# Modulation products in four column strips of TensorE, K chunks dealt to the strips

**Profiler page.** How to read it: one execution, slowest core, us unless ns; L and a number is a source line. 1 busy time by engine, 2 the same in 40 slices (tenths; PEclk the granted TensorE clock), 3 DMA queues, 4 the chain that set the end, 5 groups by cost and what they waited for, 6 DMA issues and landing times.

```text
span 3520.0 us, 52286 instructions
## 1 busy us (share of the span) xinstructions
PE 3158.6 (90%) x20664; PEld 2683.3 (76%) x20664; DVE 1710.6 (49%) x2707; ACT 1276.6 (36%) x2131; POOL 682.0 (19%) x622
## 2 busy tenths in 40 slices
PE   8999899999889889879889899899878979987898
PEld 1435399798368768768768789899768979976898
DVE  0214354553264575675665445464455535446454
ACT  0112243443244444444444234353224425422342
POOL 0000000000046446445546200000260000016000
PEclk9999999999889989989989999999979989997899
DMA  9110244545510020010010034434213434431243
GB/s 356 48 72 1 96 149 160 206 176 190 195 72 1 1 73 1 2 72 1 24 49 1 25 125 171 185 144 163 112 72 114 159 137 173 155 125 72 96 176 111
DMA packets 29739, 375.14 MB, mean 107 GB/s; under 512 B 3184, under 2 KB 4464, under 8 KB 4592
## 3 DMA queue, kind: packets, MB, share of 16 engines
q1 hardware_dynamic: 29552, 372.53, 28.7%
HBM read 371.47 MB, written 1.05 MB: 106 GB/s over the span
## 4 chain that ended last, share of the span: by engine, by line
PE 48%; issue 33%; DVE 8%; POOL 4%; DVEq 3%; ACT 3%; POOLq 1%; DMA 0%; ACTq 0%; PEldq 0%
PE bank L470 45%; DVE arena L1788 2%; POOL arena L1524 2%; PE bank L824 2%; DVEq L1772 1%; DVE arena L1848 1%; POOLq L1523 1%; DVEq L1790 1%; ACT arena L1041 1%; POOL arena L1522 1%; DVE alibi L1873 1%; DVE arena L1786 0%; DVEq L1901 0%; POOL arena L1489 0%; ACT arena L1281 0%
## 5 line engine op out<-in xcount | busy, mean ns | idle before, releaser
L470 PE MATMUL bank<-u_parts,ffn_arena 128*128 128x256 f32 x7392 | 904.8, 286 | 29.2 <-DVE u_parts L1580 22.4
L470 PEld LDWEIGHTS bank<-u_parts,ffn_arena 128*128 128x128 f32 x7392 | 901.8, 194 | 33.8 <-DVE u_parts L1580 18.1
L1041 ACT ACTIVATE arena<-bank 128x512 f32<-128x512 f32 (+3 forms) x573 | 324.1, 583 | 743.1 <-PE bank L470 333.5
L470 PE MATMUL bank<-arena 128*128 128x128 f32 (+5 forms) x4112 | 560.7, 294 | 27.5 <-ACT arena L1041 22.7
L470 PEld LDWEIGHTS bank<-arena 128*128 128x128 f32 (+2 forms) x4112 | 499.0, 194 | 79.8 <-issue 43.2
L470 PE MATMUL bank<-ffn_arena 128*128 128x256 f32 x3696 | 449.8, 285 | 13.2 <-DVE ffn_arena L1704 13.2
L470 PEld LDWEIGHTS bank<-ffn_arena 128*128 128x128 f32 x3696 | 448.4, 194 | 14.6 <-issue 8.5
L1684 DVE TENSOR_TENSOR ffn_arena<-ring,ffn_arena 128x1024 fp32r<-128x1024 f32 x308 | 363.0, 1222 | 71.1 <-ACT ffn_arena L1136 70.3
L1489 POOL TENSOR_TENSOR arena<-arena,con 128x512 f32<-128x512 f32 x224 | 286.9, 1304 | 295.4 <-PE bank L470 193.7
L1136 ACT ACTIVATE ffn_arena<-ring 128x1024 fp32r<-128x1024 f32 x308 | 307.2, 1049 | 87.8 <-DVE h L1654 70.1
L1679 DVE TENSOR_TENSOR ffn_arena<-ring,ffn_arena 128x704 fp32r<-128x704 f32 x224 | 189.8, 889 | 223.2 <-ACT ffn_arena L1133 223.2
(11 more groups left out here) (232 smaller groups left out, 3201.2 us busy)
## 6 DMA issues: line engine op xcount, KB each, us to landing
ring<-panels SPq DMA_DIRECT2D x136, 2048.0 KB, 8.2
ring<-downs SPq DMA_DIRECT2D x56, 1408.0 KB, 6.0
h<-h_in SPq DMA_DIRECT2D x1, 2048.0 KB, 24.6
con<-consts SPq DMA_DIRECT2D x1, 1472.0 KB, 20.2
alibi<-slopes SPq DMA_DIRECT2D x1, 1024.0 KB, 8.2
out<-h SPq DMA_DIRECT2D x1, 1024.0 KB, 4.8
par<-params SPq DMA_DIRECT2D x1, 461.5 KB, 3.2
lpar<-lparams SPq DMA_DIRECT2D x2, 191.5 KB, 5.4
```

The source lines that it names most:

```text
L470: return pe.matmul(o, w, x, start=first, stop=last)
L1041: return act.activation(o, i, ACT.Copy, scale=scale)
```

**Old kernel.**

| what | value |
|---|---|
| time, median of 3 runs | 3522.06 us (3521.21 to 3522.16) |
| span of the profiled execution | 3520.0 us |
| TensorE matmul busy | 3158.6 us (90%), 20664 records |
| TensorE weight load busy | 2683.3 us (76%) |
| VectorE, ScalarE, GpSimd busy | 1710.6, 1276.6, 682.0 us |
| HBM read | 371.47 MB, 106 GB/s over the span |

**Reference program.**

```python
mod_lat = jnp.split((jax.nn.silu(c) @ w_mod[i] + b_mod[i])[:, None, :], N_MOD, axis=-1)
mod_ctx = jnp.split(jax.nn.silu(c_ctx) @ w_mod[i] + b_mod[i], N_MOD, axis=-1)
u_ctx = modulate(h_ctx, mod_ctx[0], mod_ctx[1])      # h * (1 + scale) + shift
u_lat = modulate(h_lat, mod_lat[0], mod_lat[1])
```

**Modification.** The conditioning tile becomes 32 columns wide, with columns 2 to 31 zero. K chunk `k` goes to column strip `k % 4` and sums in partitions 32 (k % 4) onward, so each bank holds four partial sums of two K chunks each. ScalarE copies all 128 partitions. `turn_rows` becomes a product of 128 x 128 row values with a 0/1 table `pick` of two columns, which turns the rows and adds the four partial sums. The compiler's scratch for dynamic transfers is set to 1024.

```diff
-        cond = sb("cond", [P, DC, 2])
+        cond = sb("cond", [P, DC, 32])
...
-        mod_rows = Carve()(N_MOD * D)[0:2]
-        early_rows = alibi.rearrange("p h q -> p (h q)")[0:2]
+        mod_rows = Carve()(N_MOD * D)
+        early_rows = alibi.rearrange("p h q -> p (h q)")
...
                     for k in range(DC):
-                        last = mm(bank[0:2, 3 + slot, :], cond[:, k, :], w[:, k, :], k == 0, k == DC - 1)
+                        strip = slice(32 * (k % 4), 32 * (k % 4) + 32)
+                        last = mm(bank[strip, 3 + slot, :], cond[:, k, :], w[:, k, :], k < 4, k >= 4)
...
-                    last = pe.transpose(bank[:, 7, 2 * m:2 * m + 2], rows_at(l, m * P, P), ident[0:2, 0:2])
+                    last = mm(bank[:, 7, 2 * m:2 * m + 2], rows_at(l, m * P, P), pick, True, True)
...
-            pe.wait_ge(s["cond_ready"], 1)
+            pe.wait_ge(s["cond_ready"], 2)
...
-            act.activation(cond[:], cvec, ACT.Silu).then_inc(s["cond_ready"], 1)
+            act.activation(cond[:, :, 0:2], cvec, ACT.Silu).then_inc(s["cond_ready"], 1)
...
-                    copy(rows_at(l, (first + i) * 512, 512), bank[0:2, 3 + i % SLOTS, :]).then_inc(s["mod_copied"], 1)
+                    copy(rows_at(l, (first + i) * 512, 512), bank[:, 3 + i % SLOTS, :]).then_inc(s["mod_copied"], 1)
...
+            dve.memset(cond[:, :, 2:32], 0.0).then_inc(s["cond_ready"], 1)
...
+    c = {"pick": (t[:, None] % 32 == np.arange(2)[None, :]) * 1.0, ...}
...
-    nc = bacc.Bacc("TRN2", target_bir_lowering=False, num_devices=1)
+    nc = bacc.Bacc("TRN2", target_bir_lowering=False, num_devices=1, dynamic_dma_scratch_size=1024)
```

More of the change, by code:

```diff
@@ L82 @@
 CONSTS = [("ones", P), ("ones64", P), ("tri", 2 * P), ("ident", P), ("level", 2 * LEVELS * P),
-          ("rope_cos", SEQ), ("rope_sin", SEQ)]
+          ("rope_cos", SEQ), ("rope_sin", SEQ), ("pick", 2)]
 def columns(table):
@@ L255, in build @@
         level = const("level", 2, LEVELS, P)
-        rope_cos, rope_sin = const("rope_cos"), const("rope_sin")
+        rope_cos, rope_sin, pick = const("rope_cos"), const("rope_sin"), const("pick")
         b_mod = param("b_mod", DEPTH, MB)
@@ L2087, in constants @@
     t = np.arange(P)
-    c = {"ones": np.ones((P, P)), "ident": np.eye(P), "ones64": (t[:, None] // 64 == t[None, :] // 64) * 1.0}
+    c = {"pick": (t[:, None] % 32 == np.arange(2)[None, :]) * 1.0, "ones": np.ones((P, P)), "ident": np.eye(P), "ones64": (t[:, None] // 64 == t[None, :] // 64) * 1.0}
     c["tri"] = np.concatenate([t[:, None] <= t[None, :], t[:, None] >= t[None, :]], 1) * 1.0
```

**Estimate beforehand.** TensorE paced the panels before; with strips side by side, transfers at about 430 GB/s, 4.9 us per 2 MB panel, would bound them. Gains 18 + 30 + 4.5 - 6 - 4 = 42 us gave 3480 us, range 3463 to 3512.

**Effect.** Faster: a run takes 0.76% less time than it did.

| what | before | after |
|---|---|---|
| time, median of 4 runs | 3522.11 us (3521.21 to 3523.22) | 3496.94 us (3494.24 to 3500.08) |
| ratio, 95% interval | | 0.9924, [0.9912, 0.9937] |
| span of the profiled execution | 3520.0 us | 3497.8 us |

The kernel is 25 us, 0.76%, faster. The profiled execution after took 3499.55 us by the timer, so its trace shows 22.2 us of the gain; the other 3 us are the spread of the four runs.

A forecast was written before the change was run, and what follows sets the result against it.

The forecast's parts named there:

- the likeliest case of 3480: Whole kernel: time predicted at 3480 us, a gain of 42 us; faster by over 0.2% given 0.79.
- Strips overlap at least 1.8 times: Modulation panels: products in different strips at 1.8 times the old rate, 3.9 us a panel, under its 4.9 us load.
- The start ends with the transfers near 63 us: First ten panels: 25 MB at 430 GB/s, ending about 63 us instead of 81, a gain of 18.
- The nine panels of the third normalization end near 902 us, a gain of 30: Third normalization: three panels loaded ahead, six need 29 us of transfer from about 869 us; end near 902, not 932.7.
- The panel before a variance gives 3.5 and 1 us: Single panel before a variance: no longer covers 3.3 us of squares; gains about 3.5 us, 1 at the first normalization.
- A turn becomes two passes, so 2.6 and 3.5 us are added: Turns on the path: 65 ns each becomes two passes, adding 2.6 us for the 40 and 3.5 for the 48.
- A lower clock costs the products after the waits 4 us: Products after transfer waits: TensorE may be granted a lower clock, an estimated loss of 4 us.
- The way to the other side, strips one after another and 3530 us: Panels: strips share one stream, stay at 7 us, turns and wider loads cost more; about 3530 us; slower by over 0.2%: 0.12.

**Why the prediction was right, and where it was mis-sized.**

The time moved the way that was forecast and lay in the range, 3496.9 us in 3463 to 3512, but 17 us above the likeliest case of 3480. The main cause of the gain is that products in four column strips run side by side: a panel's 16 records (two for each of its eight float32 products) take 1.92 us instead of 7.03. Dealing the chunks to the strips, with little else changed, was worth 52 us with the new turn (3549.3 us with every chunk over the whole array, 3496.9 dealt) and 55 us with the old transpose (3526.1 with all chunks in one strip, 3470.9 dealt; the latter kernel leaves out three of the four partial sums). The main cost is the new turn: 25 us in the kernel without dealing (3524.0 to 3549.3), 26 us in the kernel with it (3470.9 to 3496.9). The kernel before, timed anew beside these runs, took 3522.1 to 3524.0 us, so differences between them are good to about 2 us.

**Strips overlap at least 1.8 times.** Right; they overlap 3.7 times (7.03 over 1.92). The Trainium skill, "TensorEngine Tiling (Array Packing)", Key Properties, says that different tiles can execute weight loads and matmuls in parallel; the trace agrees. More than 1.8 brings little here, as the panels wait for their loads: 4.9 us from one panel to the next.

**The start ends with the transfers near 63 us.** Right in kind; the panels ended at 65.7 us instead of 81.0, a gain of 15.3 us where 18 was put down. The last panel ran partly at half clock (2.8 us) after a wait of nearly 3 us for its load.

**The nine panels of the third normalization end near 902 us, a gain of 30.** They ended at 896.6 us and not 932.7, a gain of 36.0 since the start of the execution, of which 8.2 was brought along from earlier; the section itself gave 27.8.

**The panel before a variance gives 3.5 and 1 us, because the variance must then wait for 3.3 us of squares.** Undersized. It gave 5.1 us at each of the first two normalizations, its whole shrinkage. The squares were not in the way, since they and the variance go chunk by chunk: the second variance started right behind the shortened panel (at 638.11 us, the panel at 636.26 for 1.92 us). The two panels behind that variance gave nothing, as a wait for VectorE's split took their place (13.69 us where it was 3.42); the sum had rightly left them out.

**A turn becomes two passes, so 2.6 and 3.5 us are added.** This is the term that was mis-sized. The 40 turns grew from 2.61 to 17.21 us and the 48 from 3.50 to 18.20: 29.3 us where 6.1 was put down. The step took the price of a transpose of two rows, 65 ns, and doubled it. A turn is now a float32 product of two records, each with 128 x 128 weights and two moving columns. At full clock a record takes 112 ns, 225 ns a turn (24 records started in 2.70 us), and at 1.2 GHz it takes 215 ns (80 in 17.2 us). Nearly all of these turns ran at 1.2 GHz. For the first 40 the clock was down already, after the waits for transfers, and stayed down; in the 48 it fell from 1.00 to 0.50 after the first 24 records, with TensorE busy all the time.

The waits are only a small part of it. With chunks over the whole array, so that ten panels at full clock stood right before the turns, the 40 turns still took 13.9 us, at 1.00 until shortly before 85 us and at 0.50 from 85. With each panel's products made twice to fill the waits they took 13.3 us, with no gain in the total. With the table of the turn widened to 128 columns, 126 of them zeros, the 40 turns ran at 1.00 (0.95 in their first slice) and took 9.17 us, the 48 took 13.4 us (the first 24 of their 96 records at 0.50), and the whole kernel took 3482.6 us. So of some 26 us for the new turn, about 14 went with the two-column records and the low clock that comes with them (3496.9 less 3482.6). The other 12 or so (3482.6 less 3470.9) are what the product with full weights costs over a transpose; some 2.4 us of them are low clock as well, left behind by the waits, in those 24 records. These are differences of whole kernels. The turns alone are 16 us longer than the transposes (22.5 against 6.3), of which some 2.5 came back right after the first 40, where the layer's first products ran at 1.00 and, behind the transposes, 5 us at 0.50. Beyond the streamed columns, the runs do not show why the clock falls.

**A lower clock costs the products after the waits 4 us.** The 4 us had no working behind it. For the products right after the waits the traces give less. After the 40 turns they ran at 0.50 for 5.7 us (85.35 to 91.0) where the kernel before had 3.2 (86.08 to 89.3), and in the stage after the second normalization for 5.4 us (from 659.09) where it had 3.3 (from 669.72). Half of these differences is lost, 1.2 and 1.0 us. The stretches around them lost more, 2.6 us from the end of the 40 turns to the first mean and 2.4 from the second variance to the third mean. Each holds one dip of the clock to 0.50 for 3.4 us, worth 1.7 us, that the kernel before does not have there. It comes behind a wait of 1.94 us and of 1.84 us, and both kernels have these waits. The other way round, the stretch from the first variance to the second mean gained 2.3 us: there the kernel before has such a dip, at 574 to 577 us, and the changed one does not, and its products ran at 0.50 for 3.9 us instead of 5.7 at the head of the stage. The three together lost 2.7 us where 4 was forecast, and that they came so near is in part luck: what decides where such a dip falls is not shown.

**The way to the other side, strips one after another and 3530 us.** Did not happen. With all chunks in one strip, where they do run one after another, the kernel took 3526.1 us.

The sum by the trace, in us, in the order of time: 15.3 for the first ten panels, -14.6 for the 40 turns, -2.6 to the first mean, 5.1 for the panel before the first variance, 2.3 to the second mean, 5.1 for the panel before the second variance, -2.4 to the third mean, 27.8 for the nine panels of the third normalization, -14.7 for the 48 turns, and 0.9 over the rest. That makes 22.2 us, the difference of the two spans.

**What to carry to other kernels.**

Few stationary columns over many moving ones are worth dealing to column strips while TensorE, not the transfer, sets the pace; beyond that the load's time is the floor, so ask first what a load costs. Price what gathers the partial sums as carefully as what made them: here it took back nearly half of the dealing's gain, 26 of 55 us, on a stretch of the path where nothing overlaps it. And look at the granted clock inside a run of tiny products, not only after idle time; streaming more columns, even zeros, made the same row of products faster. Before a difference of 2 or 3 us in a stage is given a cause, compare where the granted clock dips in the two traces: one dip was worth 1.7 us here.

**What the runs showed of the hardware.**

- Float32 products in four column strips, 128 rows each, overlapped almost fully: 16 records of 512 columns in 1.92 us at full clock, 120 ns from one to the next (7.03 us in one strip or over the whole array, 439 ns).
- TensorE can be busy in every slice of the profile and still lose its clock. Back-to-back products with 128 x 128 weights and two moving columns went from 1.00 to 0.50 in each of the three kernels looked at (the changed one, whole array, products twice), and with 128 moving columns stayed at 1.00 in the 40 turns of both kernels that had them, and rose from 0.50 to 1.00 while the 48 turns of one of them ran. It fell in a run of 40 float32 transposes of two rows as well (3.30 us instead of 2.61, in the kernel with all chunks in one strip). The Trainium skill, "TensorE: Matmul & The Clock Gate", Part 1, has the clock follow how busy TensorE has been. By these runs the busy time in the profile is not the measure: TensorE was busy without a pause in the turns with two columns and in those with 128, and the clock differed.
- TensorE's clock dipped to 0.50 for 3.4 us behind some waits of 1.8 to 1.9 us and not behind others of the same length: at 574 and not at 800 us in the kernel before, at 790 and not at 569 us in the changed one.
- A record with two moving columns took 112 ns at full clock and one with 128 about 115 ns (80 in 9.17 us), so the extra 126 columns cost next to nothing. What sets the 112 ns was not tried; the records of both load the same 128 x 128 weights, and the weight loads were busy through nearly all of the turns in both (1.00 of 1.00 us and 8.98 of 9.17).
- The four runs of the changed kernel fell in two pairs, 3494.2 and 3494.3, 3499.6 and 3500.1 us. What sets the pair was not tried.
